# Gated activations of the first feed-forward network turned by VectorE in 32x32 blocks inside SBUF

**Profiler page.** One profiled execution on the slowest core, in us unless ns is written; L12 is line 12 of the kernel. 1 busy time (PEld: TensorE's weight loads), 2 busy tenths in 40 slices (PEclk: granted clock), 3 DMA queues, 4 the chain that ended last, 5 costly groups with the idle time before them and its releaser, 6 DMA issues.

```text
span 2579.6 us, 34609 instructions
## 1 busy us (share of the span) xinstructions
PE 2563.3 (99%) x12284; PEld 2150.3 (83%) x12284; DVE 1764.0 (68%) x2176; ACT 1233.9 (48%) x1491; POOL 18.7 (1%) x28
## 2 busy tenths in 40 slices
PE   9999999999999999999999999999999999999998
PEld 7888888888888888888888888888888888888887
DVE  6777767666557776766777776885766666666666
ACT  6545456554554444444444545555544444444443
POOL 0000000000000000000000000000000000000000
PEclk9999999999999999999999999999999999999999
DMA  8876767676568777877877587774576676666665
GB/s 309 282 251 212 228 209 241 198 236 220 181 194 265 251 255 255 256 251 251 257 254 252 178 253 228 218 229 137 164 236 219 213 215 217 215 213 216 215 211 179
DMA packets 281446, 584.35 MB, mean 227 GB/s; under 512 B 17968, under 2 KB 28384, under 8 KB 280432
## 3 DMA queue, kind: packets, MB, share of 16 engines
q1 hardware_dynamic: 279376, 574.25, 70.0%
q0 software_dynamic: 1952, 8.49, 1.1%
HBM read 580.54 MB, written 2.13 MB: 226 GB/s over the span
## 4 chain that ended last, share of the span: by engine, by line
PE 96%; DVE 2%; DMA 1%; ACT 1%; issue 0%; SPq 0%; DVEq 0%; ACTq 0%
PE acc L1280 78%; PE W L1280 16%; DMA raw<-in_w_in 1%; PE W L1386 1%; DVE wlo L1815 1%; PE W L1523 0%; ACT whi L623 0%; PE acc L1661 0%; DVE rr L2107 0%; DVE arena L1880 0%; ACT hHL L673 0%; PE acc L1386 0%; DVE raw L1828 0%; PE acc L1475 0%; DVE hHL L1888 0%
## 5 line engine op out<-in xcount | busy, mean ns | idle before, releaser
L1815 DVE TENSOR_TENSOR wlo<-raw,whi 128x1024 fp32r<-128x1024 f32 x888 | 1081.3, 1224 | 763.2 <-ACT whi L623 761.1
L623 ACT ACTIVATE whi<-raw 128x1024 fp32r<-128x1024 f32 x888 | 937.3, 1060 | 1154.8 <-PE acc L1280 827.1
L1280 PE MATMUL acc<-whi,hHL 128*128 128x512 f32 x4096 | 1024.7, 392 | 4.6 <-ACT whi L623 2.2
L1280 PEld LDWEIGHTS acc<-whi,hHL 128*128 128x128 f32 x4096 | 763.7, 188 | 163.7 <-issue 7.3
L1280 PE MATMUL acc<-wlo,hHL 128*128 128x512 f32 x2048 | 549.2, 389 | 0.0
L1280 PEld LDWEIGHTS acc<-wlo,hHL 128*128 128x128 f32 x2048 | 384.3, 188 | 81.0 <-DVE wlo L1815 0.4
L1828 DVE CUSTOM_DVE_ANT_0 raw<-raw,crow 128x1024 f32<-128x1024 f32 x192 | 234.0, 1219 | 4.1 <-DMA raw<-in_w_ada_t 4.1
L1280 PE MATMUL acc<-whi,yH 128*128 128x512 f32 x768 | 209.4, 394 | 0.0
L1280 PE MATMUL acc<-wlo,yH 128*128 128x512 f32 x768 | 205.5, 389 | 0.0
L1280 PE MATMUL acc<-whi,yL 128*128 128x512 f32 x768 | 205.5, 389 | 0.0
L1280 PEld LDWEIGHTS acc<-whi,yL 128*128 128x128 f32 x768 | 144.1, 188 | 30.3
(11 more groups left out here) (235 smaller groups left out, 1484.9 us busy)
## 6 DMA issues: line engine op xcount, KB each, us to landing
raw<-in_w_in SPq DMA_DIRECT2D x264, 512.0 KB, 4.6
raw<-in_w_ada_t SPq DMA_DIRECT2D x192, 512.0 KB, 4.7
raw<-in_w_ffn_in SPq DMA_DIRECT2D x176, 512.0 KB, 4.5
raw<-in_w_up SPq DMA_DIRECT2D x128, 512.0 KB, 4.3
raw<-in_w_down SPq DMA_DIRECT2D x128, 512.0 KB, 4.3
raw<-in_w_ffn_out SPq DMA_DIRECT2D x88, 512.0 KB, 4.8
raw<-in_w_out SPq DMA_DIRECT2D x32, 512.0 KB, 4.3
raw<-in_w_o SPq DMA_DIRECT2D x32, 512.0 KB, 4.0
```

The costliest lines, as they stand in the source:

```text
L623: act.activation(whi[:, v], raw[:, s], ACT.Copy).then_inc(S("w_hi"), 1)
L1280: return pe.matmul(o, l, r, start=start, stop=stop, skip_group_check=True)
L1815: dve.tensor_tensor(wlo[:, v], raw[:, s], whi[:, v].bitcast(F32), ALU.subtract)\
```

**Old kernel.**

| | before |
|---|---|
| time, median of 3 runs | 2582.29 us (2581.11 to 2582.32) |
| the profiled execution: its time | 2581.33 us |
| its span, from the first to the last instruction | 2579.6 us |
| TensorE matmuls busy | 2563.3 us, 99% |
| TensorE weight loads busy | 2150.3 us, 83% |
| VectorE busy | 1764.0 us, 68% |
| ScalarE busy | 1233.9 us, 48% |
| granted TensorE clock, mean share of full speed | 0.999 |

**Reference program.**

```
h = rms_norm(x, norm_ffn)
gate_up = h @ w_ffn_in            # 2048 x (2 * 5632)
ff_gate, ff_up = split(gate_up, 2)
x = x + (silu(ff_gate) * ff_up) @ w_ffn_out   # 5632 x 2048
```

**Patch.** VectorE transposes `act32` itself, in 16 instructions per pass. Each takes 32 tokens-partitions (of both token tiles) and 32 features of each of the four 128-feature blocks, 256 elements per partition, and writes them turned in 32x32 blocks into the second half of `act32` in SBUF (`gated_turned`), on the 32 partitions of those features. Instruction i reads partitions 32 (i // 4) and writes partitions 32 (i % 4) onwards. They are spread over VectorE's stream: two behind each of the low parts 20 to 23, one behind each of the low parts 0 to 7 of the next pass; in the first pass that has a down product, four behind each of the low parts 4 to 7; for the last piece, the last eight in one row behind the loop. VectorE waits for its own gated product ("ff_act") ahead of them. TensorE's turns are gone with their waits. ScalarE's copy into `yH` and `product_low` read SBUF in place of PSUM and stand further back: behind high part 8 and low part 8 of the pass, in place of high part 3 and low part 3.

```diff
--- before.py
+++ after.py
@@ -309,6 +309,7 @@
         rowB = blk(7)
         h32 = tiles(blk(4, 2))
         turned = Wf[:, 0:2 * GCOL]
+        gated_turned = act32[:, 1024:2048]
         UP = [W[:], acc[:].rearrange("p a (b n) -> p (a b) n", n=GCOL)]
         DOWN = [Wf[:, 0:2 * GCOL], Wf[:, 2 * GCOL:], acc[:, 0], acc[:, 1]]
 
@@ -984,16 +985,16 @@
 
                 if down:
                     pl.phase("ffn1")
-                    hi(); hi(); hi(); hi()
+                    for _ in range(9):
+                        hi()
                     act.wait_ge(S("ff_turn"), n)
-                    act.wait_ge(S("w_used"), pl.v + pl.ov - 4)
-                    act.activation(yH[:, 0:GT], tiles(turned), ACT.Copy).then_inc(S("ff_hi"), 1)
-                    hi(); hi(); hi(); hi()
+                    act.wait_ge(S("w_used"), pl.v + pl.ov - 9)
+                    act.activation(yH[:, 0:GT], tiles(gated_turned), ACT.Copy).then_inc(S("ff_hi"), 1)
+                    for _ in range(3):
+                        hi()
                 else:
-                    for _ in range(begin, 8):
+                    for _ in range(begin, 12):
                         hi()
-                for _ in range(4):
-                    hi()
                 if not down:
                     act.wait_ge(S("rs_in"), 1)
                 ffn_sig(pl.g, pl.v + pl.ov - 4)
@@ -1010,7 +1011,7 @@
                 ffn1(0, True, i + 1)
             pl.leave(10, 32, 24, 6, 1)
             act.wait_ge(S("ff_turn"), 11)
-            act.activation(yH[:, GT:], tiles(turned), ACT.Copy).then_inc(S("ff_hi"), 1)
+            act.activation(yH[:, GT:], tiles(gated_turned), ACT.Copy).then_inc(S("ff_hi"), 1)
             for _ in range(8):
                 hi()
             pl.g += 4
@@ -1621,11 +1622,6 @@
                 hooks = {3: lambda: turn_x1(i - 1)} if i else {1: turn_merged(3)}
                 group(8, hH, hL, (("pb_in", 3 + i) if i < 2 else ("x1", i - 1),), ready=merged_ready, hooks=hooks)
 
-            def turn_act(n):
-
-                pe.wait_ge(S("ff_act"), n)
-                turn(tokens(act32[:, 0:1024]), turned, "ff_turn")
-
             def ffn1(n, free, down, hooks={}):
                 pl.phase("ffn1" if down else "ffn1_first")
                 group(8, hH, hL, free[0:1], ready=None if down else h_ready(1, "h_hi"),
@@ -1638,13 +1634,11 @@
 
                 pe.wait_ge(S("ff_lo"), n)
                 for g in range(4):
-                    if g == 2 and not last:
-                        turn_act(n + 1)
                     group(2, yH, yL, free[g:g + 1] if g < 2 else (("ff_sum", (n - 1) * 4 + g - 1),),
                           k0=GT if last else 0)
 
             ffn1(0, (("x1", 3), ("x1", 4)), False, hooks={1: lambda: turn_x1(3)})
-            ffn1(1, (("ff_g", 1), ("ff_act", 1)), True, hooks={1: lambda: turn_act(1)})
+            ffn1(1, (("ff_g", 1), ("ff_act", 1)), True)
             with pe.Fori(0, 9) as i:
                 pl.enter(i, 32, 24, 6, 1)
                 ffn1(i + 2, (("ff_sum", i * 4 + 3), ("ff_sum", i * 4 + 4)), True)
@@ -2271,7 +2265,24 @@
 
             def product_low(n, q=slice(0, GT)):
                 dve.wait_ge(S("ff_hi"), n)
-                dve.tensor_tensor(yL[:, q], tiles(turned), yH[:, q].bitcast(F32), ALU.subtract).then_inc(S("ff_lo"), 1)
+                dve.tensor_tensor(yL[:, q], tiles(gated_turned), yH[:, q].bitcast(F32), ALU.subtract).then_inc(S("ff_lo"), 1)
+
+            def block_turns(src, dst, at, n, sem):
+
+                for i in range(at, at + n):
+                    a, j = i // 4, i % 4
+                    tok, feat = slice(32 * a, 32 * a + 32), slice(32 * j, 32 * j + 32)
+                    x = tokens(src)[tok].rearrange("p t (m f) -> p t m f", f=P)[:, :, :, feat]
+                    o = tiles(dst)[feat].rearrange("p m (t c) -> p t m c", c=P)[:, :, :, tok]
+                    ins = dve.transpose(o, x)
+                if at + n == 16:
+                    ins.then_inc(S(sem), 1)
+
+            def gated_turns(at, units, each):
+
+                for u in range(units):
+                    lo()
+                    block_turns(act32[:, 0:1024], gated_turned, at + each * u, each, "ff_turn")
 
             def add_down(g, n, v):
 
@@ -2286,26 +2297,27 @@
                 if down and not begin:
                     pl.phase("ffn1")
                 if before:
-                    lo(2)
+                    gated_turns(8, 2, 1)
                     add_down(2, n - 1, here() - 4)
-                    lo(2)
+                    gated_turns(10, 2, 1)
                     add_down(3, n - 1, here() - 4)
+                    gated_turns(12, 4, 1)
+                    lo()
                     product_low(n)
-                    lo(4)
+                    lo(3)
+                elif down:
+                    gated_turns(0, 4, 4)
+                    lo()
+                    product_low(n)
+                    lo(3)
                 else:
-                    if down:
-                        lo(4 - begin)
-                        product_low(n)
-                        lo(4)
-                    else:
-                        lo(8 - begin)
+                    lo(12 - begin)
 
                 def gated(dst, a, sem):
                     for t in range(TT):
                         ins = dve.scalar_tensor_tensor(out=dst[:, t], in0=tokens(a)[:, t], scalar=rs[:, 1, t:t + 1],
                                                        in1=gt2[:, t], op0=ALU.mult, op1=ALU.mult)
                     ins.then_inc(S(sem), 1)
-                lo(4)
                 dve.wait_ge(S("ff_sig"), n + 1)
                 gated(gt2, acc[:, PHASES["ffn1"][1] % 2], "ff_g")
                 lo(4)
@@ -2314,13 +2326,12 @@
                 lo(4)
                 dve.wait_ge(S("w_used"), here() - 4)
                 dve.wait_ge(S("ff_g"), n + 1)
+                gated(tokens(act32[:, 0:1024]), acc[:, (PHASES["ffn1"][1] + 1) % 2], "ff_act")
+                dve.wait_ge(S("ff_act"), n + 1)
                 if down:
-                    dve.wait_ge(S("ff_turn"), n)
-                gated(tokens(act32[:, 0:1024]), acc[:, (PHASES["ffn1"][1] + 1) % 2], "ff_act")
-                if down:
-                    lo(2)
+                    gated_turns(0, 2, 2)
                     add_down(0, n, here() - 4)
-                    lo(2)
+                    gated_turns(4, 2, 2)
                     add_down(1, n, here() - 4)
 
             ffn1(0, 6, False, False)
@@ -2329,8 +2340,10 @@
                 pl.enter(i, 32, 24, 6, 1)
                 ffn1(i + 2, 0, True, True)
             pl.leave(9, 32, 24, 6, 1)
+            block_turns(act32[:, 0:1024], gated_turned, 8, 8, "ff_turn")
+            lo()
             product_low(11, slice(GT, 2 * GT))
-            lo(2)
+            lo()
             add_down(2, 10, pl.v - 4)
             lo(2)
             add_down(3, 10, pl.v - 4)
```

**Estimate beforehand.** TensorE, busy 2563.3 of 2579.6 us, was taken to bound the kernel; passes +2.8, first turn -0.93 and loop end +4.7 gave +6.5, so 2588.8 us, range 2578 to 2596 (the forecast's own 2585 to 2595).

**Effect.** Run time stayed within half a per cent, up by 0.38%.

| kernel | median of 7 runs, us | lowest to highest | profiled execution, span |
|---|---|---|---|
| before | 2582.32 | 2580.84 to 2582.54 | 2579.6 |
| after | 2591.66 | 2590.09 to 2592.16 | 2589.7 |

The changed kernel takes 1.0038 times as long, interval 1.0028 to 1.0048: slower by 9.3 us, where 6.5 were forecast.

What follows compares the result with a forecast made beforehand.

Steps and rivals of the forecast that it cites:

- What goes: 0.93 a turn: TensorE's 128x128 turns in the weight-unit stream: each cost 0.93 us; 11 removed give 10.2 us less if nothing became late.
- The block turn serial, 0.42: On VectorE, each block turn takes 0.42 us without overlapping its neighbours; serial turns at 0.38 to 0.48 had chance 0.57.
- The upper bound: Block turn's price on VectorE: at most 0.48 us, called the costliest 256-element form; that would give 2594.1 us.
- First addition just in time: Down product: add_down(0), VectorE's first addition into x, ends at 1145.13; TensorE wants it at 1145.29 for unit 20.
- Second addition holds unit 22 by 1.21: Down product: add_down(1) ends late at 1151.89, so TensorE waits 1.21 us before unit 22, its third group's first weight unit.
- Ten passes, +2.8: Down products 1 to 10: each pass loses 1.21 us and gains 0.93, so +0.28 ten times.
- The first turn, -0.93: Early turn in the up product: its 16 block turns stand ahead of no addition, buffered units cover lateness, saving 0.93 us.
- End of the loop, 4.7: Last down product: eight turns in a row delay ScalarE's copy, low parts and add_down(2); TensorE waits 4.7 us once.
- Edits costed at nothing: ScalarE's copy and product_low moved from unit 4 to 9, waits and weight loads: no cost; 1.22 a pass without cover.
- The sum: Whole kernel: 2.8 - 0.93 + 4.7 = +6.5 us, giving a median of 2588.8 us.
- Does what it says: All passes: TensorE loses its turns and waits for nothing, -10.2 us, 2572; chance 0.05.
- the spare of 0.05 us: Ahead of unit 22 in the down product: without TensorE's turn, the second addition ends only 0.05 us before it is wanted.

Runs made afterwards that it cites:

- first experiment: Changed kernel without its 176 block turns, ScalarE waiting for the gated product instead, down products reading unturned activations: 2570.7 us, ratio 0.9958 to the kernel before.
- third experiment: Changed kernel with block turns behind the fourth addition, the last piece alone turned by TensorE in the down product ahead: 2570.74 us, ratio 0.9960 to the kernel before.
- fourth experiment: Changed kernel with every block turn reading and writing partitions 0 to 31, so down products get other data: 2582.12 us, ratio 1.0002 to the kernel before.
- experiment 7: Changed kernel with modulation work behind units 1, 3, ..., 15, none in the down product, block turns unmoved: 2579.49 us, ratio 0.9994 to the kernel before.
- experiment 2: Changed kernel with all block turns behind the fourth addition, the last piece's 16 in one row behind the loop: 2581.81 us, ratio 1.0000 to the kernel before.

**Why the prediction was right, point by point.**

- **What goes: 0.93 a turn.** Right, 0.89 by the length of the passes. The first and third experiments gain it.
- **The block turn serial, 0.42.** Right in kind, 6% short: 0.445 from start to start. The fourth experiment and the first turn of each pass show that the change of quarter makes the difference, not the turn itself. That a copy out of PSUM came so near to a turn inside SBUF is luck, as no row tied the two. The upper bound was misread: 0.48 is not the costliest form of 256 elements, as the trace before has one of 0.533 (L1979). Nothing hangs on it at 0.445.
- **First addition just in time.** Right: unit 20 is 0.04 late, 1147.51 against 1144.75 + 2.72.
- **Second addition holds unit 22 by 1.21.** Right place; by the weight loads it is 1154.42 - 1147.51 - 5.44 = 1.47. The addition starts 5.56 behind unit 20's load (1153.07 - 1147.51), where 5.38 was worked out: eight turns at 0.025 more each are 0.2. The signal takes 0.13 and not the 0.05 read from the earlier trace rows. 1.21 + 0.18 + 0.08 = 1.47.
- **Ten passes, +2.8.** The mis-sized term: +0.53 a pass, +5.3. Ten repeats made 2.5 us out of a quarter. A wait that is the small difference of long queues is only as good as the price of each member: of the quarter, the turns made some 0.2 and the signal 0.08.
- **The first turn, -0.93.** ACT's copy still waits (2.50 us) and no idle PE follows, as said:

```profile
777.25 1.06 ACT L992 ACTIVATE yH<-arena 128x1024 fp32r<-128x1024 f32 x1 [2.50 <-DVE arena L2277]
```

- **End of the loop, 4.7.** Right: 4.9, by the chain that was written down; eight turns at 0.025 more are the 0.2.
- **Not foreseen:** the half clock behind that wait, 1.5 us. The sum has no term for it.
- **Edits costed at nothing.** Right: experiment 1 keeps them all and loses nothing.
- **The sum.** +6.5 forecast. With 2.5 more in the passes, 0.2 at the end and 1.5 of clock that is 10.7; the network grew by 10.56, the medians by 9.3. Outside the network, where both kernels run the same work, the profiled executions differ by +0.6 ahead of it and -1.0 behind it. Of the -1.0, two shorter waits of PE make 0.8 (1.24 to 0.86 and 0.81 to 0.42); what moves them was not settled, and the seven runs of the kernel before lie 1.7 apart. So the forecast missed the network by 4.1 us, and that it missed the medians by only 2.9 is luck.
- **Rivals.** "Does what it says" was ruled out because the spare of 0.05 us has no room for a turn, and the first experiment shows a spare of that size. The third experiment reaches its time with ten of the eleven pieces, once the turns stand elsewhere: the forecast priced the order of the instructions, not the idea.

**What to carry to other kernels.**

Moving work from the busiest engine to one with idle time is paid for where the receiving engine's queue delays something that the busiest one waits for. Find the next instruction in that queue which releases the bottleneck, put the moved work behind it, and peel off the last pass, where no other work covers it. Here the same 176 block turns make the kernel 9.3 us slower in one order, and 160 of them, with the last piece left to TensorE, 10.5 us faster in another.

**What the runs showed of the hardware.**

Block turns of 32 partitions x 256 elements of 4 bytes take 0.436 us (median) and hold DVE's queue for 0.445 each when each writes or reads another quarter of the partitions than the last, for 0.345 when all stay in one (experiment 4): neighbours overlap by 0.06 to 0.08 then, as other rows of DVE do.

A long gap without matmuls on PE was paid twice. Behind each of the four at the end of the loop the granted clock was 0.50, the 1.2 GHz level, and the next two units took longer than 2 x 2.72 us. How much longer did not follow the length of the gap: 1.5 us behind 3.95 (experiment 4), 2.8 behind 4.46 (experiment 7), 1.5 behind 4.95 (the changed kernel), 2.2 behind 8.37 (experiment 2). In and behind the 1.53 us waits it stayed at 1.00, as these stretches of the changed kernel show:

```profile
1150.00:1154.40 4.40, 3.31 (x15) 2.42 (x13) 4.19 (x8) 2.12 (x2) 0.00 (x0) 1.00 0.83 266
1154.40:1158.00 3.60, 3.58 (x16) 2.96 (x17) 3.51 (x5) 0.52 (x2) 0.00 (x0) 1.00 0.60 190
```
